# A stick-breaking mixer: running sums as two split products, scores issued two pairs ahead

## The chip, the core and the metric

One core of one Trainium2 chip runs the whole step. It has five engines that run side by side, each through its own program in order, and wait for each other by semaphores: TensorE (PE in the profile; its weight loads are PEld), VectorE (DVE), ScalarE (ACT), GpSimd (POOL) and SyncE (SP, whose queue issues the DMAs). TensorE writes to PSUM (here eight banks of 512 columns), the others read it there. The metric is device time in microseconds (us), the median over runs.

## What is computed

One inference step of a trunk of four layers for 288 tokens (256 of a prompt, 32 of a sample with 128 tokens of history). Layer 1's token mixer is the stick-breaking attention, and only this layer is touched. For each of 16 heads of width 64, cut to what matters:

```python
z = jnp.einsum('bqhd,bkhd->bhqk', qb, kb) * SB_SCALE
before = jnp.arange(nk)[None, :] < tq[:, None]
log_fail = jnp.where(before, jax.nn.log_sigmoid(-z), 0.0)
rest = lax.cumsum(log_fail, axis=3, reverse=True) - log_fail
att = jnp.where(before, jnp.exp(jax.nn.log_sigmoid(z) + rest), 0.0)
outs.append(jnp.einsum('bhqk,bkhd->bqhd', att, vb))
```

So each attention weight needs a running sum over the later keys of softplus(z), which is -log_sigmoid(-z).

## The kernel before, in words

The trunk's matrix products (nearly all of the time) are done in a split format: each operand is written as a head (rounded to `float32r`, a format that TensorE takes in one pass) plus a remainder (the difference, rounded too), and three products head x head, head x remainder, remainder x head are summed. `WHI`/`WLO` are the two parts of a weight tile, `HH`/`HL` and `XGH`/`XGL` those of activations. ScalarE writes the heads, VectorE the remainders.

The stick-breaking mixer is written by hand, as one function `sb_mix` on each of TensorE, ScalarE and VectorE. It goes over eight pairs of heads, s = 0 to 7. Keys stand on the partitions, queries in the columns; a head's columns are 448 (`SBW`): 256 queries on the first 128 keys, 128 queries on the next 128, and 32 columns each for the sample's old and new keys. For a pair s:

- TensorE, `scores(s)`: products of `BQ` with `BK`, `BKP` in full precision into the bank pair 2(s mod 3), then four split-format products of `IDENTR` and `BMASKR` that add a large negative number where a key is masked. It signals `bz_done`.
- ScalarE (L786 to L788): `BE` = log(1 + exp(-|z|)) in three passes, then `be_out`. `BE` has two buffers, so it waits for the sums of s-2.
- VectorE (L1293): `BE` += max(z, 0), which completes softplus(z); then `bsp_out`.
- TensorE, `sums(s)`: adds to the scores in the bank the running sum of `BE` over the keys, as a product with `BTRI` (a triangle of -1, and a block of -1 for the keys that stand in another group), three products for each of the two heads, in full precision; then `bs_done`.
- VectorE (L1289): `BATT` = min(bank, 0), then `bt_out`, which frees the bank pair.
- ScalarE (L795): `BATT` = exp(`BATT`); then `batt_out`.
- TensorE, `outputs(s)`: products of `BATT` with the values `BVT`, `BVP` into bank 6 or 7; then `bo_done`.
- ScalarE (L802) copies that bank to the head `HH`, VectorE (L1298) writes the remainder `HL`, for the output projection `bo` that follows.

The order on each engine is that of the loop in its `sb_mix`. TensorE's turn s has sums(s-1), outputs(s-2), scores(s+1). ScalarE's has the three passes of s, exp of s-1, HH of s-2. VectorE's has the minimum of s-1, the softplus of s, HL of s-2. Around the loop `tokens(x)` transposes keys and values for the outputs to memory (`BVT`, `BKT`), in banks that the loop uses at other times. The projection starts behind the last of them, and needs its weights split into `WHI`, `WLO`; four such tiles are split ahead.

Of the kernel before, what the change touches and what calls it, by code (L numbers as in the profile page):

```python
# [15 lines left out]
T = TP + TS  # L16
# [10 lines left out]
P = 128  # L27
# [79 lines left out]
def hybrid_trunk_kernel(nc, d, o):  # L107

    ctx = ExitStack()
    with ctx:  # L110
# [3 lines left out]
        def at(name, shape, offset, dt=F32):  # L114
            return nc.alloc_sbuf_tensor_at(name, shape, dt, offset=offset)
# [84 lines left out]
        IDENTR = at("IDENTR", [P, P], o_mix + DB * BLK + 12288 + 5120 + 20 * SBW, F32R)  # L200
        BTRI = at("BTRI", [P, 2, P], o_mix + DB * BLK + 12288 + 4096 + 20 * SBW)
        assert DB * BLK + 12288 + 4096 + 20 * SBW + 1536 <= 32 * BLK
        oa = o_h + 8 * BLK
        BV = at("BV", [P, DB, T], oa)
        BVT = at("BVT", [P, 3, D], oa + DB * BLK)
# [54 lines left out]
        def sem(name):  # L260
            return ctx.enter_context(nc.semaphore(name))
# [37 lines left out]
            sem(n) for n in ("cvs_done", "cvs_out", "cvs_dma", "nst_done", "nst_out", "nst_dma", "m_out", "m_dma")]  # L299

        b_in, bxp_done, bxp_out, b_dma, bpad = [sem(n) for n in ("b_in", "bxp_done", "bxp_out", "b_dma", "bpad")]
        bmask_out = sem("bmask_out")
        bz_done, be_out, bsp_out, bs_done, bt_out, batt_out, bo_done, bo_hi, bo_lo = [
            sem(n) for n in ("bz_done", "be_out", "bsp_out", "bs_done", "bt_out", "batt_out", "bo_done", "bo_hi",
                             "bo_lo")]

        c_in, css_q, css_out, cpast_done, cpast_out, krot_done, kro_out, cstat_done, cv_out, cy_out, cs_out_q = [
            sem(n) for n in ("c_in", "css_q", "css_out", "cpast_done", "cpast_out", "krot_done", "kro_out",
                             "cstat_done", "cv_out", "cy_out", "q_scale_out")]
        cq_hi, cq_lo, ckv_out, ck_hi, ck_lo, uq_out, kn_out, msk_in, msk_out = [  # L310
            sem(n) for n in ("cq_hi", "cq_lo", "ckv_out", "ck_hi", "ck_lo", "uq_out", "kn_out", "msk_in", "msk_out")]
# [285 lines left out]
        def _(act):  # L597
# [167 lines left out]
            def sb_mix(i):  # L765

                def tokens(x):
                    act.wait_ge(bxp_done, x + 1)
                    if x < 2:
                        act.activation(BKP[:, 4 * x:4 * x + 4, :], PS[:, 2 + x, :].rearrange("p (b t) -> p b t", b=4),  # L770
                                       ACT.Copy).then_inc(bxp_out, 1)
                    else:
                        kv, y = divmod(x - 2, 6)
                        tb, half = divmod(y, 2)
                        n = TBS[tb][2]
                        act.activation((BVT, BKT)[kv][0:n, tb, 512 * half:512 * (half + 1)],
                                       PS[0:n, SB_BANK[x], :], ACT.Copy).then_inc(bxp_out, 1)

                for x in range(2):
                    tokens(x)  # L780
                for s in range(BH // 2 + 2):
                    if s < BH // 2:
                        act.wait_ge(bz_done, s + 1)
                        if s >= 2:
                            act.wait_ge(bs_done, s - 1)
                        link(act.activation(BE[:, s % 2], PS[:, 2 * (s % 3):2 * (s % 3) + 2, 0:SBW], ACT.Abs))  # L786
                        link(act.activation(BE[:, s % 2], BE[:, s % 2], ACT.Exp, scale=-1.0))
                        act.activation(BE[:, s % 2], BE[:, s % 2], ACT.Ln, bias=1.0).then_inc(be_out, 1)  # L788
                    if s < 2:
                        for x in (2, 3, 4, 5) if s == 0 else (6, 7):  # L790
                            tokens(x)
                    t = s - 1
                    if 0 <= t < BH // 2:
                        act.wait_ge(bt_out, t + 1)
                        act.activation(BATT[:, t % 2], BATT[:, t % 2], ACT.Exp).then_inc(batt_out, 1)  # L795
                    if s >= 7:
                        tokens(2 * s - 6)
                        tokens(2 * s - 5)
                    t = s - 2
                    if t >= 0:  # L800
                        act.wait_ge(bo_done, t + 1)
                        act.activation(HH[:, t, :], PS[:, 6 + t % 2, 0:T], ACT.Copy).then_inc(bo_hi, 1)  # L802

            def mla_cq_hi(i):
                act.wait_ge(group_out, ST["dq", i].g1)
# [145 lines left out]
        def _(dve):  # L951
# [325 lines left out]
            def sb_mix(i, evac_last):  # L1277
                dve.wait_ge(b_in, 16 * 5)
                dve.tensor_copy(IDENTR[:], IDENT[:])
                dve.tensor_scalar(BMASKR[:], BMASK[:], -1.0, 2.0 ** 100, ALU.add, ALU.mult).then_inc(bmask_out, 1)  # L1280
                evac_last()
                for s in range(BH // 2 + 2):
                    z = PS[:, 2 * (s % 3):2 * (s % 3) + 2, 0:SBW]
                    t = s - 1
                    if 0 <= t < BH // 2:
                        dve.wait_ge(bs_done, t + 1)
                        if t >= 2:
                            dve.wait_ge(bo_done, t - 1)
                        dve.tensor_scalar(BATT[:, t % 2], PS[:, 2 * (t % 3):2 * (t % 3) + 2, 0:SBW], 0.0, None,  # L1289
                                          ALU.min).then_inc(bt_out, 1)  # L1290
                    if s < BH // 2:
                        dve.wait_ge(be_out, s + 1)
                        dve.scalar_tensor_tensor(BE[:, s % 2], z, 0.0, BE[:, s % 2], ALU.max, ALU.add) \  # L1293
                           .then_inc(bsp_out, 1)
                    t = s - 2
                    if t >= 0:
                        dve.wait_ge(bo_hi, t + 1)
                        dve.tensor_tensor(HL[:, t, :], PS[:, 6 + t % 2, 0:T], HH[:, t, :].bitcast(F32),  # L1298
                                          ALU.subtract).then_inc(bo_lo, 1)
# [210 lines left out]
        def _(pool):  # L1510
# [25 lines left out]
            for i in range(DEPTH):  # L1536
# [28 lines left out]
                elif i % 3 == 1:  # L1565

                    pool.wait_ge(group_out, ST["bqkv", i].g0 + 1)
                    pool.memset(BK[:, :, T:384], 0.0).then_inc(bpad, 1)
                    res = ST["bo", i]
                else:  # L1570
                    pool.wait_ge(group_out, ST["dq", i].g1)
                    link(pool.tensor_tensor(CSQ[:], CQF[:], CQF[:], ALU.mult))
                    link(pool.tensor_tensor(CSQ[:, 0, :], CSQ[:, 0, :], CSQ[:, 1, :], ALU.add))
                    pool.tensor_tensor(CSS[:, 0, :], CSQ[:, 0, :], CSQ[:, 2, :], ALU.add).then_inc(css_q, 1)
                    pool.wait_ge(css_q, 1)
# [7 lines left out]
                    pool.wait_ge(css_out, 1)  # L1583
# [9 lines left out]
        def _(pe):  # L1593
# [248 lines left out]
            def sb_mix(i):  # L1842
# [32 lines left out]
                    ins.then_inc(bz_done, 1)  # L1875

                def sums(s):
                    pe.wait_ge(bsp_out, s + 1)
                    for a in range(2):
                        z, sp_ = PS[:, 2 * (s % 3) + a, :], BE[:, s % 2, a, :]  # L1880
                        mm(z[:, 0:SBW], BTRI[:, 0, :], sp_, False, True, skip_group_check=True)
                        mm(z[:, 128:256], BTRI[:, 1, :], sp_[:, 256:384], False, True, skip_group_check=True)
                        ins = mm(z[:, 384:416], BTRI[:, 1, :], sp_[:, 416:448], False, True, skip_group_check=True)
                    ins.then_inc(bs_done, 1)

                def outputs(s):
# [28 lines left out]
                for s in range(1, BH // 2 + 2):  # L1915
                    if s - 1 < BH // 2:
                        sums(s - 1)
                    if s == 1:
                        tokens(6)
                        tokens(7)  # L1920
                    if s >= 7:
                        if s == 7:
                            pe.wait_ge(bt_out, 6)
                        tokens(2 * s - 6)
                        tokens(2 * s - 5)
                    if 2 <= s < BH // 2 + 1:
                        outputs(s - 2)
                    if s + 1 < BH // 2:
                        scores(s + 1)
                pe.wait_ge(bt_out, 8)  # L1930

                def ready(k):
# [51 lines left out]
            def mla_up(i):  # L1984
                st = ST["uq", i]

                def key_rope():
# [5 lines left out]
                    pe.wait_ge(css_q, 1)  # L1993
# [15 lines left out]
                for c in range(12):  # L2009
# [7 lines left out]
                    if c == 1:  # L2017
                        key_rope()
                    if c == 3:
                        pe.wait_ge(css_out, 1)  # L2020
# [253 lines left out]
```

## Time and profile before

| what | value |
|---|---|
| median of three runs | 1922.34 us (1919.23 to 1925.59) |
| the profiled execution's own time | 1925.8 us |
| its span, from the first to the last instruction | 1924.0 us |
| TensorE busy | 1821.0 us, 95% |
| VectorE busy | 1148.3 us, 60% |
| ScalarE busy | 864.4 us, 45% |
| chain that ended last | 87% on TensorE, 8% on VectorE, 3% on ScalarE |

The stick-breaking loop lies between about 693 and 742 us of the span, a fortieth of it. A busy share over the whole span is a mean over stages with different limits, so the rows below are taken from that stretch. In a timeline row the time in brackets is how long the engine had been idle before it, and who released it; rows of the same form that follow each other are merged, with their count behind the x. A full-precision product appears as two matmuls. A matmul's recorded length includes the way through the array, so the time that it takes from its neighbours is read from start to start.

### The profile page before, as it was taken

The page shows a single profiled execution, that of the slowest core. Times are in us where ns is not written, and L with a number is a line of the kernel's source. Part 1 is how long each engine was busy: PE and PEld are TensorE (multiplying, and loading weights), DVE is VectorE, ACT ScalarE, POOL GpSimd, SP SyncE. Part 2 cuts the span into 40 slices and gives each one's busy share as a digit, 9 for nine tenths or more (in the row PEclk, how much of TensorE's full clock was granted, in tenths as well). Part 3 has the DMA queues.
Part 4 walks back from the last instruction along what each step waited for, and adds up shares of the span by engine and source line. Part 5 has one row for each costly group of instructions (what it writes and reads, how often), then busy time and mean ns, then how long its engine had stood idle before and what let it go on. Part 6 is the DMA issues. An engine that isn't in the chain of part 4 may idle for free.

```text
span 1924.0 us, 34719 instructions
## 1 busy us (share of the span) xinstructions
PE 1821.0 (95%) x13562; PEld 1677.8 (87%) x13562; DVE 1148.3 (60%) x1843; ACT 864.4 (45%) x1454; POOL 177.9 (9%) x121
## 2 busy tenths in 40 slices
PE   5999898899999999999999999999999898999996
PEld 4999754699999988999987799999999653999995
DVE  5886445566655545655566676556886455566553
ACT  2665311255544465554444555444654311355432
POOL 2000113020010001100120010011000132110011
PEclk9999998899999999999999999999999999999998
DMA  4565322445555533555533155554565223555551
GB/s 130 156 166 169 122 82 99 137 146 172 165 163 173 164 123 104 159 167 165 166 113 108 56 156 163 168 167 144 165 175 169 83 88 110 166 159 161 172 164 58
DMA packets 155869, 272.98 MB, mean 142 GB/s; under 512 B 22677, under 2 KB 28258, under 8 KB 155754
## 3 DMA queue, kind: packets, MB, share of 16 engines
q1 hardware_dynamic: 155754, 271.37, 45.2%
q8 instruction: 82, 1.34, 0.3%
q14 instruction: 33, 0.27, 0.0%
HBM read 250.55 MB, written 20.78 MB: 141 GB/s over the span
## 4 chain that ended last, share of the span: by engine, by line
PE 87%; DVE 8%; ACT 3%; issue 1%; SPq 1%; POOL 1%; DMA 0%; POOLq 0%; ACTq 0%; DVEq 0%
PE PS L1595 85%; PE PS L1600 2%; DVE WLO L974 1%; DVE QT L1246 1%; SPq L352 1%; DVE QT L1251 1%; ACT PB L875 1%; DVE C L1208 0%; DVE BST L1185 0%; DVE XGL L993 0%; DVE TMP L1482 0%; POOL SQ L1526 0%; ACT TMP L926 0%; DVE NT L999 0%; DVE NV L1005 0%
## 5 line engine op out<-in xcount | busy, mean ns | idle before, releaser
L974 DVE TENSOR_TENSOR WLO<-RAWT,WHI 128x512 fp32r<-128x512 f32 (+1 forms) x904 | 644.8, 730 | 505.3 <-ACT WHI L620 503.4
L620 ACT ACTIVATE WHI<-RAWT 128x512 fp32r<-128x512 f32 (+1 forms) x904 | 554.2, 626 | 665.5 <-PE PS L1595 664.9
L1595 PE MATMUL PS<-XGH,WHI 128*128 128x288 f32 x1776 | 527.2, 297 | 17.3 <-DVE WLO L974 17.2
L1595 PE MATMUL PS<-HH,WHI 128*128 128x288 f32 (+1 forms) x1792 | 530.0, 296 | 10.5 <-DVE HL L1273 10.5
L1595 PE MATMUL PS<-HH,WLO 128*128 128x288 f32 (+1 forms) x1792 | 530.8, 296 | 0.0
L1595 PE MATMUL PS<-HL,WHI 128*128 128x288 f32 (+1 forms) x1792 | 529.8, 296 | 0.0
L1595 PE MATMUL PS<-XGH,WLO 128*128 128x288 f32 x1776 | 524.7, 295 | 0.0
L1595 PE MATMUL PS<-XGL,WHI 128*128 128x288 f32 x1776 | 523.8, 295 | 0.0
L1595 PEld LDWEIGHTS PS<-XGH,WHI 128*128 128x128 f32 x1776 | 333.4, 188 | 23.2 <-DVE WLO L974 16.1
L1595 PEld LDWEIGHTS PS<-HH,WHI 128*128 128x128 f32 x1792 | 338.3, 189 | 13.7 <-ACT NST L763 13.5
L1595 PEld LDWEIGHTS PS<-HL,WHI 128*128 128x128 f32 x1792 | 338.3, 189 | 0.0
L1595 PEld LDWEIGHTS PS<-HH,WLO 128*128 128x128 f32 x1792 | 338.2, 189 | 0.0
L1595 PEld LDWEIGHTS PS<-XGL,WHI 128*128 128x128 f32 x1776 | 333.4, 188 | 0.2
L1595 PEld LDWEIGHTS PS<-XGH,WLO 128*128 128x128 f32 x1776 | 333.4, 188 | 0.2
L1526 POOL TENSOR_TENSOR SQ<-X 128x1152 f32<-128x1152 f32 x18 | 44.6, 2479 | 1203.9 <-DVE X L986 745.8
L1548 POOL TENSOR_TENSOR SX<-HH,HL 128x1024 f32<-128x1024 f32 x8 | 24.6, 3078 | 502.8 <-PE PS L1595 387.7
L1595 PE MATMUL PS<-VTOK,KG 128*128 128x512 f32 x128 | 65.1, 633 | 0.0
L926 ACT ACTIVATE TMP<-TMP 128x1152 f32<-128x1152 f32 x32 | 37.4, 1168 | 32.9 <-DVE TMP L1482 32.9
L1482 DVE SCALAR_TENSOR_TENSOR TMP<-PS,RSTD 128x1152 f32<-128x1152 f32 x32 | 43.4, 1358 | 6.8 <-PE PS L1595 6.7
L1595 PEld LDWEIGHTS PS<-VTOK,KG 128*128 128x128 f32 x128 | 22.7, 198 | 24.7 <-issue 24.6
L634 ACT ACTIVATE XGH<-X,COLS 128x288 fp32r<-128x288 f32 x64 | 29.1, 525 | 33.2 <-DVE X L1021 22.5
L1040 DVE SCALAR_TENSOR_TENSOR CV__88<-TMPX,COLS,CV__88 128x291 f32<-128x291 f32 x96 | 43.6, 517 | 0.0
(331 smaller groups left out, 1482.2 us busy)
## 6 DMA issues: line engine op xcount, KB each, us to landing
RAWT<-in_w_ff_dram SPq DMA_DIRECT2D x256, 512.0 KB, 3.7
RAWT<-in_a_w_up_dram SPq DMA_DIRECT2D x64, 512.0 KB, 3.8
RAWT<-in_a_w_down_dram SPq DMA_DIRECT2D x32, 512.0 KB, 3.7
RAWT<-in_b_w_qkv_dram SPq DMA_DIRECT2D x24, 512.0 KB, 3.8
RAWT<-in_a_w_q_dram SPq DMA_DIRECT2D x16, 512.0 KB, 3.7
RAWT<-in_a_w_k_dram SPq DMA_DIRECT2D x16, 512.0 KB, 3.8
RAWT<-in_a_w_v_dram SPq DMA_DIRECT2D x16, 512.0 KB, 3.9
C<-in_state_mlstm_C_dram SPq DMA_DIRECT2D x8, 1024.0 KB, 5.5
```

The source lines that it names most:

```text
L352: sp.dma_start(out, in_).then_inc(s, 16)
L620: act.activation(hi, raw, ACT.Copy).then_inc(weight_hi, 1)
L634: ins = act.activation(XGH[:, f, :], X[:, f, :], ACT.Copy, scale=COLS[:, gain(nu) + f:gain(nu) + f + 1])
L875: ins = act.activation(PB[:, p % 3, a, k0:k0 + n], PS[:, b0 + a, k0:k0 + n], ACT.Exp, bias=c[:, 1, a, x:x + 1], scale=CVQ[:, 4, x:x + 1], ...
L926: act.activation(TMP[:], TMP[:], ACT.Square).then_inc(h_sq, 1)
L974: dve.tensor_tensor(lo, raw, hi, ALU.subtract).then_inc(weight_lo, 1)
L1040: ins = dve.scalar_tensor_tensor(CV_[:, a, 0:291], TMPX[:, a, j:j + 291], COLS[:, w0:w0 + 1], CV_[:, a, 0:291], ALU.mult, ALU.add)
L1482: dve.scalar_tensor_tensor(TMP[:], PS[:, 4 * b:4 * b + 4, 0:T], 0.0, over4(RSTD[:]), ALU.max, ALU.mult).then_inc(group_out, 1)
L1526: link(pool.tensor_tensor(SQ[:], x, x, ALU.mult))
L1548: link(pool.tensor_tensor(SX[:, :, 0:TP], HH[:, H4, 0:TP].bitcast(F32), HL[:, H4, 0:TP].bitcast(F32), ALU.add))
L1595: return pe.matmul(out, lhsT, rhs, start=start, stop=stop, **kw)
L1600: return pe.transpose(out, in_, IDENT[0:n, 0:n])
```

## The change

In `sb_mix`, four things, and one beside it:

- VectorE writes `BE` as a head `BEH` (a copy that rounds, L1298 of the new kernel) and a remainder `BEL` (the difference, L1300). The three steps wait for each other. `BTRI` is rounded in place to `BTRIR` once (its values 0 and -1 are exact).
- `sums` becomes two halves: the head half waits for `bsp_hi`, the remainder half for `bsp_out`. Each has three products per head, in the split format.
- TensorE's turn s issues scores(s+2) in place of scores(s+1); the first turn issues scores 2 and 3.
- On ScalarE HH of s-2 stands ahead of exp of s-1 and of the token copies.
- In the latent-attention stage a semaphore (`css_q`) is replaced by counting another to two.

```diff
+        BTRIR = at("BTRIR", [P, 2, P], o_mix + DB * BLK + 12288 + 4096 + 20 * SBW, F32R)
+        BEH = at("BEH", [P, 2, 2, SBW], o_xg, F32R)
+        BEL = at("BEL", [P, 2, 2, SBW], o_xg + 16 * SBW, F32R)
...
+                    t = s - 2
+                    if t >= 0:
+                        act.wait_ge(bo_done, t + 1)
+                        act.activation(HH[:, t, :], PS[:, 6 + t % 2, 0:T], ACT.Copy).then_inc(bo_hi, 1)
                     t = s - 1
                     if 0 <= t < BH // 2:
                         act.wait_ge(bt_out, t + 1)
...
                     if s >= 7:
                         tokens(2 * s - 6)
                         tokens(2 * s - 5)
-                    t = s - 2
-                    if t >= 0:
-                        act.wait_ge(bo_done, t + 1)
-                        act.activation(HH[:, t, :], PS[:, 6 + t % 2, 0:T], ACT.Copy).then_inc(bo_hi, 1)
...
                 dve.tensor_copy(IDENTR[:], IDENT[:])
+                dve.tensor_copy(BTRIR[:], BTRI[:])
...
-                        dve.scalar_tensor_tensor(BE[:, s % 2], z, 0.0, BE[:, s % 2], ALU.max, ALU.add) \
+                        link(dve.scalar_tensor_tensor(BE[:, s % 2], z, 0.0, BE[:, s % 2], ALU.max, ALU.add))
+                        dve.tensor_copy(BEH[:, s % 2], BE[:, s % 2]).then_inc(bsp_hi, 1)
+                        dve.wait_ge(bsp_hi, s + 1)
+                        dve.tensor_tensor(BEL[:, s % 2], BE[:, s % 2], BEH[:, s % 2].bitcast(F32), ALU.subtract) \
                            .then_inc(bsp_out, 1)
...
                 def sums(s):
-                    pe.wait_ge(bsp_out, s + 1)
-                    for a in range(2):
-                        z, sp_ = PS[:, 2 * (s % 3) + a, :], BE[:, s % 2, a, :]
-                        mm(z[:, 0:SBW], BTRI[:, 0, :], sp_, False, True, skip_group_check=True)
...
+                    for ready, sp2, last in ((bsp_hi, BEH, False), (bsp_out, BEL, True)):
+                        pe.wait_ge(ready, s + 1)
+                        for a in range(2):
+                            z, sp_ = PS[:, 2 * (s % 3) + a, :], sp2[:, s % 2, a, :]
+                            mm(z[:, 0:SBW], BTRIR[:, 0, :], sp_, False, True, skip_group_check=True)
...
-                    if s + 1 < BH // 2:
-                        scores(s + 1)
+                    for t in (2, 3) if s == 1 else (s + 2,):
+                        if t < BH // 2:
+                            if t == 2:
+                                pe.wait_ge(bxp_out, 4)
+                            scores(t)
```

On TensorE, behind sums(0): the two token groups, then scores (rows on BQ, BK, BKP and BMASKR) and what comes next. Before:

```order
L1600 MATMUL PS<-IDENT,BV 32x128 x8
L1595 MATMUL PS<-BQ,BK 128x256 x2
L1595 MATMUL PS<-BQ,BK 128x128 x2
L1595 MATMUL PS<-BQ,BK 128x32 x2
L1595 MATMUL PS<-BQ,BKP 128x32 x2
L1595 MATMUL PS<-BMASKR,IDENTR 128x2x128
L1595 MATMUL PS<-BMASKR,IDENTR 128x32
L1595 MATMUL PS<-BMASKR,IDENTR 128x2x128
L1595 MATMUL PS<-BMASKR,IDENTR 128x32
L1595 MATMUL PS<-BE,BTRI 128x448
L1595 MATMUL PS<-BE,BTRI 128x128
L1595 MATMUL PS<-BE,BTRI 128x32
```

The same place in the changed kernel:

```order
L1607 MATMUL PS<-IDENT,BV 32x128 x8
L1602 MATMUL PS<-BQ,BK 128x256 x2
L1602 MATMUL PS<-BQ,BK 128x128 x2
L1602 MATMUL PS<-BQ,BK 128x32 x2
L1602 MATMUL PS<-BQ,BKP 128x32 x2
L1602 MATMUL PS<-BMASKR,IDENTR 128x2x128
L1602 MATMUL PS<-BMASKR,IDENTR 128x32
L1602 MATMUL PS<-BMASKR,IDENTR 128x2x128
L1602 MATMUL PS<-BMASKR,IDENTR 128x32
L1602 MATMUL PS<-BQ,BK 128x256 x2
L1602 MATMUL PS<-BQ,BK 128x128 x2
L1602 MATMUL PS<-BQ,BK 128x32 x2
```

Behind scores(2) stood sums(1); now scores(3) stand there, and sums(1) behind them, six products on BEH and then six on BEL.

On VectorE, one turn in the middle of the loop (BATT is the minimum, the first BE row the softplus). Before:

```order
L1289 TENSOR_SCALAR BATT<-PS 128x896
L1293 SCALAR_TENSOR_TENSOR BE<-PS,BE 128x896
L1298 TENSOR_TENSOR HL<-PS,HH 128x288
L1289 TENSOR_SCALAR BATT<-PS 128x896
L1293 SCALAR_TENSOR_TENSOR BE<-PS,BE 128x896
```

After:

```order
L1293 TENSOR_SCALAR BATT<-PS 128x896
L1297 SCALAR_TENSOR_TENSOR BE<-PS,BE 128x896
L1298 CAST BEH<-BE 128x896
L1300 TENSOR_TENSOR BEL<-BE,BEH 128x896
L1305 TENSOR_TENSOR HL<-PS,HH 128x288
L1293 TENSOR_SCALAR BATT<-PS 128x896
```

Two operations of full width come between the softplus of a pair and the minimum that follows.

On ScalarE, one turn (three passes on BE, then the exponential BATT and the copy HH). Before:

```order
L786 ACTIVATE BE<-PS 128x896
L787 ACTIVATE BE<-BE 128x896
L788 ACTIVATE BE<-BE 128x896
L795 ACTIVATE BATT<-BATT 128x896
L802 ACTIVATE HH<-PS 128x288
```

After:

```order
L789 ACTIVATE BE<-PS 128x896
L790 ACTIVATE BE<-BE 128x896
L791 ACTIVATE BE<-BE 128x896
L798 ACTIVATE HH<-PS 128x288
L802 ACTIVATE BATT<-BATT 128x896
```

The copy HH of pair s-2 has moved ahead of the exponential of pair s-1.

## Rows read from the trace of the kernel before

**Rows 1.** windows 695 to 746 us: span; PE, PEld, DVE, ACT, POOL busy; clock; DMA share
```profile
695.00:746.00 51.00, 49.71 (x437) 39.76 (x436) 20.96 (x25) 38.72 (x53) 0.00 (x0) 1.00 0.10 35
```

**Rows 2.** chain that ended last, in order of time: start us, us, what
```profile
702.59 30.77 PE PS L1595 x272
```

**Rows 3.** timeline of one pair: start us, us, engine, line, form [idle before, releaser]
```profile
709.53 2.56 PE L1595 MATMUL PS<-BE,BTRI 128*128 128x448 f32 x12
...
709.72 0.92 ACT L786 ACTIVATE BE<-PS 128x896 f32<-128x896 f32 x1 [0.53 <-PE PS L1595]
...
711.65 0.95 ACT L788 ACTIVATE BE<-BE 128x896 f32<-128x896 f32 x1
...
712.02 0.87 PE L1595 MATMUL PS<-BATT,BVT 128*64 128x256 f32 x8
...
712.13 1.09 DVE L1289 TENSOR_SCALAR BATT<-PS 128x896 f32<-128x896 f32 x1 [2.44 <-PE PS L1595]
...
713.14 1.08 DVE L1293 SCALAR_TENSOR_TENSOR BE<-PS,BE 128x896 f32<-128x896 f32 x1
...
713.14 1.07 PE L1595 MATMUL PS<-BQ,BK 64*128 64x256 f32 x12
...
713.25 0.95 ACT L795 ACTIVATE BATT<-BATT 128x896 f32<-128x896 f32 x1 [0.66 <-DVE BATT L1289]
...
714.11 0.39 ACT L802 ACTIVATE HH<-PS 128x288 fp32r<-128x288 f32 x1
...
714.36 0.63 PE L1595 MATMUL PS<-BMASKR,IDENTR 128*128 128x256 f32 x4
...
714.53 0.46 DVE L1298 TENSOR_TENSOR HL<-PS,HH 128x288 fp32r<-128x288 f32 x1 [0.32 <-ACT HH L802]
...
714.85 2.56 PE L1595 MATMUL PS<-BE,BTRI 128*128 128x448 f32 x12
```

**Rows 4.** waits between 692 and 746 us: total us, times, longest
```profile
ACT BE L786 <- PE PS L1595: 3.7, 6, 1.1
```

**Rows 5.** timeline at the start of the stage
```profile
694.88 1.96 PE L1600 MATMUL PS<-IDENT,BV 128*128 128x128 f32 x16
...
697.99 1.09 DVE L1293 SCALAR_TENSOR_TENSOR BE<-PS,BE 128x896 f32<-128x896 f32 x1 [4.06 <-ACT BE L788]
...
701.55 1.04 PE L1600 MATMUL PS<-IDENT,BV 128*32 128x128 f32 x8
```

**Rows 6.** timeline at the end of the stage
```profile
735.53 2.58 PE L1595 MATMUL PS<-BE,BTRI 128*128 128x448 f32 x12 [0.15 <-DVE BE L1293]
...
739.27 0.95 ACT L795 ACTIVATE BATT<-BATT 128x896 f32<-128x896 f32 x1 [2.54 <-DVE BATT L1289]
...
740.13 1.06 ACT L776 ACTIVATE BKT<-PS 128x512 f32<-128x512 f32 x2
...
741.61 0.38 PE L1595 MATMUL PS<-HH,WHI 128*128 128x288 f32 x1
```

**Rows 7.** groups by form on VectorE: xcount | busy us, mean ns | idle before
```profile
L1279 DVE CAST IDENTR<-IDENT 128x128 fp32r<-128x128 f32 x1 | 0.2, 221 | 0.0
...
L1280 DVE TENSOR_SCALAR BMASKR<-BMASK 128x448 fp32r<-128x448 f32 x1 | 0.4, 386 | 0.0
...
L1379 DVE TENSOR_TENSOR CKL<-CKV,CKH 128x832 fp32r<-128x832 f32 x1 | 1.0, 1020 | 0.0
```

**Rows 8.** timeline of TensorE at two products of 416 columns
```profile
1018.55 0.35 PE L1595 MATMUL PS<-CKL,WHI 128*128 128x416 f32 x1
...
1018.73 0.35 PE L1595 MATMUL PS<-CKH,WLO 128*128 128x416 f32 x1
```

**Rows 9.** the latent-attention stretch: windows row, then timeline rows of eight products
```profile
1050.00:1061.80 11.80, 10.59 (x70) 6.90 (x72) 6.86 (x20) 6.53 (x27) 0.00 (x0) 0.57 0.01 2
...
1053.11 1.65 PE L1595 MATMUL PS<-KN,QN 64*128 64x128 f32 x8
...
1061.44 0.93 PE L1595 MATMUL PS<-KN,QN 64*128 64x128 f32 x8
```

More of the change, by code:

```diff
@@ L301, in hybrid_trunk_kernel @@
         b_in, bxp_done, bxp_out, b_dma, bpad = [sem(n) for n in ("b_in", "bxp_done", "bxp_out", "b_dma", "bpad")]
-        bmask_out = sem("bmask_out")
+        bmask_out, bsp_hi = sem("bmask_out"), sem("bsp_hi")
         bz_done, be_out, bsp_out, bs_done, bt_out, batt_out, bo_done, bo_hi, bo_lo = [
@@ L305, in hybrid_trunk_kernel @@
                              "bo_lo")]
-        c_in, css_q, css_out, cpast_done, cpast_out, krot_done, kro_out, cstat_done, cv_out, cy_out, cs_out_q = [
-            sem(n) for n in ("c_in", "css_q", "css_out", "cpast_done", "cpast_out", "krot_done", "kro_out",
+        c_in, css_out, cpast_done, cpast_out, krot_done, kro_out, cstat_done, cv_out, cy_out, cs_out_q = [
+            sem(n) for n in ("c_in", "css_out", "cpast_done", "cpast_out", "krot_done", "kro_out",
                              "cstat_done", "cv_out", "cy_out", "q_scale_out")]
@@ L1573, in _ @@
                     link(pool.tensor_tensor(CSQ[:, 0, :], CSQ[:, 0, :], CSQ[:, 1, :], ALU.add))
-                    pool.tensor_tensor(CSS[:, 0, :], CSQ[:, 0, :], CSQ[:, 2, :], ALU.add).then_inc(css_q, 1)
-                    pool.wait_ge(css_q, 1)
+                    pool.tensor_tensor(CSS[:, 0, :], CSQ[:, 0, :], CSQ[:, 2, :], ALU.add).then_inc(css_out, 1)
+                    pool.wait_ge(css_out, 1)
                     pool.memset(MSKF[:], 0.0).then_inc(msk_in, 1)
@@ L1582, in _ @@
                     pool.tensor_tensor(CSS[:, 1, :], CSQ[:, 0, :], CSQ[:, 1, :], ALU.add).then_inc(css_out, 1)
-                    pool.wait_ge(css_out, 1)
+                    pool.wait_ge(css_out, 2)
                     res = ST["co", i]
@@ L1877, in sums @@
                 def sums(s):
-                    pe.wait_ge(bsp_out, s + 1)
-                    for a in range(2):
-                        z, sp_ = PS[:, 2 * (s % 3) + a, :], BE[:, s % 2, a, :]
-                        mm(z[:, 0:SBW], BTRI[:, 0, :], sp_, False, True, skip_group_check=True)
-                        mm(z[:, 128:256], BTRI[:, 1, :], sp_[:, 256:384], False, True, skip_group_check=True)
-                        ins = mm(z[:, 384:416], BTRI[:, 1, :], sp_[:, 416:448], False, True, skip_group_check=True)
+                    for ready, sp2, last in ((bsp_hi, BEH, False), (bsp_out, BEL, True)):
[3 more added lines that the diff above has]
+                            mm(z[:, 0:SBW], BTRIR[:, 0, :], sp_, False, True, skip_group_check=True)
+                            mm(z[:, 128:256], BTRIR[:, 1, :], sp_[:, 256:384], False, True, skip_group_check=True)
+                            ins = mm(z[:, 384:416], BTRIR[:, 1, :], sp_[:, 416:448], False, True,
+                                     skip_group_check=True)
                     ins.then_inc(bs_done, 1)
@@ L1992, in key_rope @@
                     mm(PS[:, 7, 0:T], KPERM[:, 1, :], CKR_[:])
-                    pe.wait_ge(css_q, 1)
+                    pe.wait_ge(css_out, 1)
                     for tb in range(2):
@@ L2019, in mla_up @@
                     if c == 3:
-                        pe.wait_ge(css_out, 1)
+                        pe.wait_ge(css_out, 2)
                         pe.wait_ge(kro_out, 1)
```

## The prediction

> **What bounds the kernel now.** Read first the busy time by stretch: in the stick-breaking stretch TensorE is busy 49.71 of 51.00 us, ScalarE 38.72 and VectorE 20.96, at the full granted clock [rows 1]. Then the chain of waits: it stays on TensorE for 30.77 us without a break, through six of the eight head pairs [rows 2]. So the middle of this stage is TensorE's work, end to end, and everything outside the stage is left as it is. Last, the timeline of one pair [rows 3], which gives the cycle. Sums start at 709.53, outputs at 712.02, the next scores at 713.14, their mask products at 714.36, and the next sums at 714.85. That is 2.49 + 1.12 + 1.22 + 0.49 = 5.32 us per pair, with no gap. ScalarE works 709.72 to 712.60, then 713.25 to 714.50 (2.88 + 0.86 + 0.39 = 4.13 us) and waits for scores and for VectorE; those waits for scores add up to 3.7 us in the stage [rows 4]. VectorE has about 2.5 us of work per pair and waits 2.44 us for the sums [rows 3].
>
> The profiled execution took 1925.8 us for a span of 1924.0, 1.8 us lying around it; the median of the runs is 1922.34, 3.5 us lower. I work out a difference in the stage and add it to both.
>
> **The change part by part.**
>
> *Sums as head and remainder products.* Removed per pair: six products in full precision, which the trace records as twelve matmuls and 2.49 us. Added: twelve matmuls in the split format, six on BEH and six on BEL. A split-format product of 416 columns follows its neighbour by 0.18 us [rows 8]; for 448 I take 0.20. The narrow ones (128 and 32 columns) are not shown in this form at 128; the four mask products, two of 256 and two of 32 columns, take 0.49 us together, 0.12 each [rows 3], and I take 0.12. One half is then 2 x (0.20 + 0.12 + 0.12) = 0.88, both 1.76 us. Bounds: 0.80 a half if narrow ones come closer together than the mask products; 1.07 if a product of 128 columns costs 0.21, the mean of the removed passes. TensorE needs 1.76 + 1.12 + 1.71 = 4.59 us per pair, down 0.73.
>
> The Trainium skill (FP8 and Floating Point Precision, TensorE Precision Notes) has true FP32 as four passes through the array and reduced-precision FP32 as a single truncated read; by that rule two products cost half of 2.49, 1.25 us, 0.62 a half. The trace shows two recorded matmuls per full-precision product, and none that would let 128 columns be told; the sum by this rule is given with the rival that it feeds.
>
> *What VectorE gets.* Per pair a cast BEH<-BE and a difference BEL, each behind a wait for its predecessor. The cast is not in the trace at this size: 128 elements took 0.221 us, a one-input operation on 448 took 0.386 [rows 7], so 0.000516 us per element, and 896 give 0.62. From above: at the rate of the two-input difference it would be 1.09. From below: 0.50, if the constant part shrinks. The difference CKL on 832 elements took 1.020 us [rows 7]; 896 give 1.09, with 0.1 either way, as this row is nearly of the size. I take 0.62 and 1.09, the nearest rows.
>
> *The loop that is left.* VectorE takes its work in program order: minimum of pair s-1 (L1289, BATT), then the three steps of pair s. The minimum waits for the remainder sums of s-1; the remainder sums of s wait for the difference of s. So from one remainder start to the next: product 0.88, passing to VectorE 0.15, minimum until the next may start 1.01, sum BE 1.08 and hand-over 0.04, cast 0.62 and 0.03, difference 1.09 and 0.05. That is 4.95 us. It is longer than TensorE's 4.59 and ScalarE's 4.13, so this loop sets the pace: 0.37 us per pair less than 5.32. Before, the same loop was 2.60 + 1.01 + 1.12, about 4.7, hidden under TensorE.
>
> *Scores two pairs ahead.* Scores of s+2 go into the bank pair of s-1, so they wait for the minimum of s-1, which ends about when outputs(s-2) end; they are then early by a pair. That takes away ScalarE's wait for scores, but ScalarE is not what the loop runs through, so I count it as nothing in the middle. At the start it costs: scores(2) and scores(3) both stand before sums(1).
>
> *Start.* The first sum BE (L1293) ends at 699.08 [rows 5], where the sums used to start. Now the cast ends at 699.74, the difference at 700.87, the first remainder sums run 700.87 to 701.75. TensorE then does two token groups (0.97, the row at 701.55 without the last one's way out) and two scores of 1.71 each, to 706.14. The head half of pair 1 is ready by 704.68 (minimum until 702.91, then 1.12 and 0.65), so sums(1) start at 706.14 and the remainder half at 707.02. The scores inserted here are what delays them.
>
> *Middle and tail.* Six loops of 4.95 bring the remainder sums of pair 7 to 736.72, ending 737.60. Then two token groups (738.57) and outputs(6) (739.69). On ScalarE HH of pair 6 now stands ahead of the exponential of pair 7: that exponential could start at 738.9, when its minimum is done, but HH waits for outputs(6) and ends at 740.1, so it runs to 741.0. Before, it ran right behind its minimum, at 739.27 [rows 6]. The two BKT copies behind it (0.53 each by the row) end at 742.1, the last token group is through at 742.6, and the output projection starts there: 741.61 before [rows 6], 742.6 after, **+1.0 us**. Split up: to the end of the last sums 38.94 us before (699.08 to 735.53 + 2.49 [rows 6]) and 38.52 after, -0.4, since the start eats most of what six shorter loops give; from there to the projection 3.6 before and 5.0 after, +1.4.
>
> *At nothing.* The cast BTRIR (0.29 by the same line through two rows) comes ahead of the BV evacuation; TensorE's transposes of BV start at 694.88, and VectorE had been done 4.06 us before 697.99, at 693.93 [rows 5], so 0.95 us covers it; without that cover it is 0.3. One semaphore of the latent-attention stage is dropped and another counted to two: same instants. The projection's weight split resumes on ScalarE about 2 us later (the shift, and two BKT copies that now stand behind the last HH); the four tiles split ahead of the stage cover it, and without them it would cost those 2 us. After it TensorE works without gaps, so the shift is carried whole.
>
> **Rivals.**
> 1. *The loop is longer:* the cast runs at one element per cycle (1.09). For: the largest one-input operation that writes this format is half its size. Against: 448 elements in 0.386 us is already faster than that rate. Seven times 0.47 gives +3.3, in all +4.3: 1926.6. With 1.07 a half on top about +6.5.
> 2. *The loop is shorter and TensorE or its equal sets the pace:* 4.59 to 4.7 us. For: the pieces of 0.15 and 0.05 are hand-overs that I rounded up. Six times -0.3 and a little at the start: -1.0 in all, 1921.3. By the four-pass rule of the Trainium skill (FP8 and Floating Point Precision) the loop would be 4.69, the same place.
> 3. *Slower, the clock:* TensorE now has gaps in each pair (0.36 of 4.95 us) and streams for less of the time, and the granted clock falls to 1.2 GHz here. For: in the latent-attention stretch, with TensorE busy 10.59 of 11.80 us, the mean granted clock is 0.57 [rows 9], and eight products of the same form took 1.65 us there against 0.93 at the full 2.4 GHz [rows 9], 1.77 times. Against: this stretch kept 1.00 with 97% busy [rows 1]. Price: TensorE's 4.59 becomes 8.1 us per pair, 3.2 over the loop; a fall as long as that stretch holds 1.5 pairs, +4.7. One fall at the start and one at the tail: +9.4 + 1.0, 1932.7. It decides from one fall of 12 us on. The Trainium skill (TensorE: Matmul & The Clock Gate, A second HAM failure mode) says that short idle times between groups of matmuls, with PSUM banks cycling, make the clock go back and forth; the trace agrees in the latent-attention stretch (0.57) and not in this one (1.00).
> 4. *The lookahead does not look ahead:* three bank pairs are all in use, so scores(s+2) wait for the minimum of s-1 and only change places with idle time. That is inside the forecast; were it the other way, and ScalarE's 3.7 us of waits the gain, the time would be 1922.34 + 1.0 - 3.7 = 1919.6.
>
> **How the numbers follow.** Forecast (+1.0, own range -0.8 to +3): 0.66. Rival 1: 0.14. Rivals 2 and 4: 0.12. Rival 3: 0.08. The likeliest is 1922.34 + 1.0 = 1923.3 (1926.8 for an execution like the profiled one). The three runs before lie within 3.3 us of their median; 0.3% is 5.8 us, about what a measurement can tell from no change. The range takes in rival 4 with some of that spread below, rival 1 with its worse end above, and leaves out most of rival 3: 1917.5 to 1929. Faster by over 0.3% has only the spread and no mechanism: 0.03. Slower: 0.07 of rival 3 and 0.02 of rival 1's end, 0.09. Within: 0.88.
>
> **What would show it.** Right: two halves of six split products of about 0.9 us each, remainder starts 4.9 to 5.0 us apart, VectorE's idle time before the minimum near 1 us, scores never waited for by ScalarE, the projection's first product 42 to 45 us behind the end of the first BE sum (42.53 before), the clock at 1.00 there. Wrong in a step: a cast of 1.0 us or more, six split products above 1.07 us, pairs at 4.6 us or below, a granted clock under 1.00 between 695 and 746 us, or a first weight split of the projection that TensorE waits for.

## The result: 0.2% slower, and a granted clock that falls in the stage

The changed kernel took 1924.06 us (median of 20 runs, 1921.96 to 1929.05), the kernel before 1919.61 us on the same chip (20 runs): ratio 1.0022, 95% interval 1.0013 to 1.0030. That is 4.5 us where the forecast was 1.0, inside the 0.3% called no change and inside the range. Of the forecast time, 1923.3 us, it is 0.8 off, which is luck: the kernel before is 2.7 us faster over the 20 runs than over the three of them that the forecast started from, and the step is 3.5 us larger than forecast. The profiled execution took 1927.45 us, span 1925.7.

First the windows of the changed kernel, over the stretch of [rows 1] and then over parts of it (same columns).

```profile
695.00:746.00 51.00, 46.45 (x384) 40.20 (x384) 31.85 (x38) 32.22 (x43) 0.00 (x0) 0.87 0.10 35
685.00:697.50 12.50, 11.23 (x100) 10.45 (x100) 6.10 (x9) 9.40 (x15) 0.00 (x0) 1.00 0.08 30
697.50:701.00 3.50, 3.50 (x24) 2.63 (x22) 3.43 (x4) 2.70 (x4) 0.00 (x0) 0.51 0.14 55
701.00:727.50 26.50, 24.79 (x248) 21.95 (x246) 19.28 (x24) 19.77 (x25) 0.00 (x0) 1.00 0.18 59
727.50:734.50 7.00, 6.43 (x32) 5.54 (x32) 5.07 (x7) 2.86 (x4) 0.00 (x0) 0.56 0.00 0
734.50:743.00 8.50, 6.66 (x59) 5.62 (x56) 2.72 (x4) 4.45 (x8) 0.00 (x0) 0.90 0.01 2
```

VectorE's work rose from 20.96 us [rows 1] to 31.85, ScalarE is busy for 32.22 in place of 38.72, and the granted clock, 1.00 throughout before, is 0.87: two stretches of 0.51 and 0.56, the 1.2 GHz level, and a third that begins at 741.9. The first sum BE ends at 694.59 (693.50 + 1.09, the first row below) and the projection starts at 741.89 (a row further down), so the stage is 47.30 us, against 42.53 before and 43.5 forecast.

```profile
693.50 1.09 DVE L1297 SCALAR_TENSOR_TENSOR BE<-PS,BE 128x896 f32<-128x896 f32 x1 [3.85 <-ACT BE L791]
```

The chain of waits in the middle, where [rows 2] had one unbroken piece of TensorE:

```profile
705.29 1.09 DVE BATT L1293
706.38 1.01 DVE BE L1297
...
707.41 0.64 DVE BEH L1298
...
708.07 1.10 DVE BEL L1300
...
709.22 1.04 PE PS L1602 x6
...
710.29 1.09 DVE BATT L1293
```

The chain is now the loop through VectorE that the prediction drew, and it comes round in 5.00 us (705.29 to 710.29; forecast 4.95, before 5.32). The two new VectorE operations in the groups by form of 694 to 745 us (as [rows 7]):

```profile
L1300 DVE TENSOR_TENSOR BEL<-BE,BEH 128x896 fp32r<-128x896 f32 x8 | 8.7, 1093 | 0.3
...
L1298 DVE CAST BEH<-BE 128x896 fp32r<-128x896 f32 x8 | 5.0, 627 | 0.3
```

Forecast were 1.09 and 0.62 us. The waits between 692 and 748 us:

```profile
ACT HH L798 <- PE PS L1602: 17.1, 8, 4.9
DVE BATT L1293 <- PE PS L1602: 10.8, 8, 3.9
...
ACT BE L789 <- PE PS L1602: 1.3, 1, 1.3
```

ScalarE's waits for scores went from 3.7 us [rows 4] to one of 1.3, so the lookahead does look ahead; what ScalarE no longer waits for there, it waits for at HH (17.1 us). TensorE's timeline at both ends (as [rows 5, 6]), with four rows of the middle:

```profile
695.31 1.02 PE L1602 MATMUL PS<-BEH,BTRIR 128*128 128x448 f32 x6 [1.16 <-DVE BEH L1298]
696.44 1.03 PE L1602 MATMUL PS<-BEL,BTRIR 128*128 128x448 f32 x6
697.31 1.69 PE L1607 MATMUL PS<-IDENT,BV 128*32 128x128 f32 x8
698.93 1.92 PE L1602 MATMUL PS<-BQ,BK 64*128 64x256 f32 x12
...
703.39 1.01 PE L1602 MATMUL PS<-BEH,BTRIR 128*128 128x448 f32 x6
704.25 1.01 PE L1602 MATMUL PS<-BEL,BTRIR 128*128 128x448 f32 x6
...
709.22 1.03 PE L1602 MATMUL PS<-BEL,BTRIR 128*128 128x448 f32 x6
710.18 0.87 PE L1602 MATMUL PS<-BATT,BVT 128*64 128x256 f32 x8
...
728.07 1.63 PE L1602 MATMUL PS<-BEH,BTRIR 128*128 128x448 f32 x6 [1.72 <-DVE BEH L1298]
729.54 1.76 PE L1602 MATMUL PS<-BEL,BTRIR 128*128 128x448 f32 x6
...
735.93 1.00 PE L1602 MATMUL PS<-BEL,BTRIR 128*128 128x448 f32 x6
...
741.04 1.18 PE L1607 MATMUL PS<-IDENT,BK 128*32 128x128 f32 x8 [1.84 <-ACT BKT L779]
741.89 0.56 PE L1602 MATMUL PS<-HH,WHI 128*128 128x288 f32 x1
742.25 0.44 PE L1602 MATMUL PS<-HL,WHI 128*128 128x288 f32 x1
742.50 0.44 PE L1602 MATMUL PS<-HH,WLO 128*128 128x288 f32 x1
```

Three times TensorE stood idle for over 1 us (the brackets: 1.16, 1.72 and 1.84 us, twice for BEH, once for BKT), and soon after it works more slowly, at the granted clock of about 0.5: the same twelve score products take 1.92 us in place of 1.07 [rows 3], six sum products 1.63 and 1.76 in place of 1.00. The third stretch falls on the projection, whose products follow each other by 0.25 us there. In the middle, 701.00 to 727.50, TensorE was busy for 24.79 of 26.50 us, and the clock stayed at 1.00.

### The profile page after: what moved, and what is told of

Read it like the earlier page. It is cut to its first block, busy times and chain, and to the rows that moved or that the text cites. A ratio compares the mean times of both kernels' runs of the same rounds, so it can differ in the third digit from the quotient of the medians.

```text
span 1925.7 us, 34736 instructions
## 1 busy us (share of the span) xinstructions
PE 1818.7 (94%) x13562; PEld 1681.5 (87%) x13562; DVE 1161.1 (60%) x1860; ACT 864.2 (45%) x1454; POOL 177.9 (9%) x121
## 4 chain that ended last, share of the span: by engine, by line
PE 85%; DVE 9%; ACT 3%; issue 1%; SPq 1%; POOL 1%; DMA 0%; POOLq 0%; ACTq 0%; DVEq 0%
PE PS L1602 83%; PE PS L1607 2%; DVE WLO L977 1%; DVE QT L1249 1%; SPq L355 1%; DVE QT L1254 1%; ACT PB L878 1%; DVE C L1211 0%; DVE XGL L996 0%; DVE BST L1188 0%; DVE BE L1297 0%; DVE BEL L1300 0%; DVE TMP L1489 0%; DVE BATT L1293 0%; POOL SQ L1533 0%
```

## Theories, and the experiments that tell them apart

Theory 1: the sum is right (stage 43.5 to 44 us), and the rest of the stage is the granted clock, which falls because TensorE now has idle times. Theory 2: the loop itself is worse than summed, at its start and end, and the clock changes little. Theory 3: for the total, a few us of shift move where the clock falls in later stages, whatever the stage does. The stage is the time from the end of the first BE sum to the projection's first product, read from each run's profiled execution; the ratio comes from the timed runs. Where a kernel has added mask products, they only fill time: they add the mask once more to a bank where that changes nothing that is read.

| run | stage, us | stretches at 1.2 GHz from the first sum to the projection's first products | its profiled execution, us | ratio to before, 95% |
|---|---|---|---|---|
| before, three profiled executions | 42.53 to 42.54 | 0 | 1925.8, 1918.5, 1919.6 | 1 |
| after, e8_after, e12_after | 47.30, 47.62, 47.62 | 3 each | 1927.5, 1923.5, 1923.1 | 1.0022 (1.0013 to 1.0030); 1.0013 (1.0003 to 1.0023) |
| e1_fill, e9_fill | 43.74, 43.74 | 0 | 1920.3, 1922.0 | 1.0022 (1.0012 to 1.0033); 1.0024 (1.0016 to 1.0033) |
| e2_split | 42.54 | 1 | 1919.9 | 1.0007 (0.9998 to 1.0016) |
| e3_ahead | 45.51 | 0 | 1920.6 | 1.0014 (1.0005 to 1.0023) |
| e4_ends | 40.87 | 0 | 1922.3 | 1.0005 (0.9996 to 1.0014) |
| e5_delay | 43.81 | 0 | 1920.7 | 0.9999 (0.9988 to 1.0011) |
| e6_delay | 44.29 | 0 | 1923.4 | 1.0012 (1.0003 to 1.0021) |
| e7_ends_delay | 42.62 | 0 | 1920.5 | 1.0000 (0.9988 to 1.0012) |

**e1_fill: TensorE's idle times filled.** The changed kernel with 38 such mask products where TensorE was idle: in the order of the cut, 9 behind scores(1), 14 ahead of the last token groups, 9 behind outputs(4) and 6 behind outputs(5); `fill(b0, n)` issues n of them into banks b0 and b0 + 1. The signal that pair 7's scores are done comes behind the third of these, so ScalarE starts on them later, not earlier.

```diff
-                    ins.then_inc(bz_done, 1)
+                    if s == 1:
+                        ins = fill(2, 9)
+                    if s < 7:
+                        ins.then_inc(bz_done, 1)
...
+                        if s == 9:
+                            fill(0, 14)
...
+                    if s == 6:
+                        fill(2, 9).then_inc(bz_done, 1)
+                    if s == 7:
+                        pe.wait_ge(bt_out, 7)
+                        fill(0, 6)
```

> The changed kernel with extra mask products (256 columns, split format, 0.12 us each) put only where TensorE sat idle: 9 behind scores(1), 9 behind outputs(4), 6 behind outputs(5), 14 ahead of the last token groups. They add a large negative number once more where a key is masked, or write banks that are done with. The stage is measured from the end of the first BE sum to the projection's first product: 42.53 us before, 47.30 changed. Theory 1 (the granted clock): the falls at 697, 728 and 742 us go, the clock is 1.00 through the stage, its length comes to 43.5 to 44, and the ratio to the kernel before to 1.000 to 1.001. Theory 2 (the chain of waits alone makes the loss, the falls are beside the point): the length stays near 47 us and the ratio near 1.002.

Its windows, and then its timeline: TensorE at the first and at another filled place, and the two ends of the stage (693.12 + 1.09 to 737.95):

```profile
695.00:746.00 51.00, 49.69 (x456) 44.29 (x457) 34.44 (x42) 34.92 (x50) 0.00 (x0) 1.00 0.13 45
```

```profile
693.12 1.09 DVE L1297 SCALAR_TENSOR_TENSOR BE<-PS,BE 128x896 f32<-128x896 f32 x1 [3.85 <-ACT BE L791]
...
693.82 1.11 PE L1602 MATMUL PS<-BMASKR,IDENTR 128*128 128x256 f32 x8
694.93 1.03 PE L1602 MATMUL PS<-BEH,BTRIR 128*128 128x448 f32 x6
...
724.26 1.34 PE L1602 MATMUL PS<-BMASKR,IDENTR 128*128 128x256 f32 x9
726.05 1.02 PE L1602 MATMUL PS<-BEH,BTRIR 128*128 128x448 f32 x6 [0.45 <-DVE BEH L1298]
...
737.95 0.38 PE L1602 MATMUL PS<-HH,WHI 128*128 128x288 f32 x1
```

More work, less time: the clock stays at 1.00, so TensorE gets through 72 more recorded products in these 51 us (added ones and more of the projection's), and the stage is 43.74 us, 0.2 from the hand sum. Theory 2 falls. But the total's ratio did not move, where theory 1 expected 1.000 to 1.001; that is the matter of e9 to e12.

**e2_split and e3_ahead: each half of the change alone.** In e2 the sums are split, while scores stay one pair ahead and HH behind the exponential. In e3 scores run two ahead and HH goes first, while the sums stay in full precision on BE (`FULL` lists the pairs for which they do, here all eight).

```diff
e2:
-                    for t in (2, 3) if s == 1 else (s + 2,):
...
+                    if s + 1 < BH // 2:
+                        scores(s + 1)
e3:
+FULL = tuple(range(8))
...
-                    for ready, sp2, last in ((bsp_hi, BEH, False), (bsp_out, BEL, True)):
...
+                    for ready, n, sp2 in ((bsp_out, s + 1, BE),) if s in FULL else \
+                            ((bsp_hi, hi, BEH), (bsp_out, s + 1, BEL)):
```

> One part alone: the sums as head and remainder products; scores one pair ahead and the order of HH as before. By the durations, with the clock at 1.00: first remainder sums 1.8 us later, then seven loops of 5.0 in place of 5.3, no insertion at the start, the tail as before: stage 41.4 us, 1.1 shorter than before, ratio 0.9994. Theory 1: TensorE has the same idle times at start and tail as in the changed kernel and some fall of the clock is likely (each 3.4 us at half clock costs about 1.5), so 41.4 to 45, ratio 0.9994 to 1.001. Theory 2: 41.4 to 42.

> The other part alone: scores two pairs ahead and HH ahead of the exponential, with the sums in full precision as before. By the durations: the inserted scores(3) put sums(1) 1.7 us later, the middle stays at 5.3 to 5.4 per pair, HH ahead of the exponential costs about 1.3 in the tail: stage 45.5 us, 3 longer than before, ratio 1.0015. Theory 1: TensorE stays busy with the full-precision sums, so the clock stays at 1.00. Theory 2 expects the same length and says nothing on the clock.

TensorE's timeline at e2's first sums, and then e3's end of the stage:

```profile
694.80 1.02 PE L1602 MATMUL PS<-BEH,BTRIR 128*128 128x448 f32 x6 [1.17 <-DVE BEH L1298]
695.92 1.11 PE L1602 MATMUL PS<-BEL,BTRIR 128*128 128x448 f32 x6
696.88 1.89 PE L1607 MATMUL PS<-IDENT,BV 128*32 128x128 f32 x8
698.70 1.75 PE L1602 MATMUL PS<-BQ,BK 64*128 64x256 f32 x12
```

```profile
739.12 1.10 PE L1612 MATMUL PS<-IDENT,BK 128*32 128x128 f32 x8 [1.83 <-ACT BKT L780]
739.98 0.38 PE L1607 MATMUL PS<-HH,WHI 128*128 128x288 f32 x1
```

e2 has the first fall, behind the same idle time (1.17 us) as the changed kernel, and not the other two; it is 1.1 us over the 41.4 expected without a fall. e3 is 45.51 us at full clock, as expected to 0.01. It waits 1.83 us ahead of its last token group, as the changed kernel does, and keeps its clock: that idle time alone is not enough. So the first fall comes with the split, and the later two only where both halves stand together. The idle times go with that in part: at the second place it is 1.72 us in the changed kernel, 1.06 in e3 and 0.78 in e2; at the third 1.84, 1.83 and 0.59.

**e4_ends: split products for pairs 1 to 6 alone.** Pairs 0 and 7 in full precision, scores one ahead, HH as before: theory 1's own proposal, without the wait for BEH at the start.

```diff
+FULL = (0, 7)
...
+                    for ready, n, sp2 in ((bsp_out, s + 1, BE),) if s in FULL else \
+                            ((bsp_hi, hi, BEH), (bsp_out, s + 1, BEL)):
```

> The split sums for pairs 1 to 6 only, pairs 0 and 7 in full precision, scores one pair ahead and HH as before. By the durations: no cast and difference ahead of the first sums and of the last ones, so the stage is 41.0 us, 1.5 shorter than before, ratio 0.9992. Theory 1: fewer idle times of TensorE at both ends than with the split for all pairs, so fewer falls of the clock than there. Theory 2: 41 us whatever the clock.

Its windows, and the start of its sums:

```profile
695.00:746.00 51.00, 48.96 (x449) 42.25 (x448) 32.21 (x39) 39.31 (x54) 0.00 (x0) 1.00 0.11 36
```

```profile
698.99 2.58 PE L1607 MATMUL PS<-BE,BTRIR 128*128 128x448 f32 x12 [0.51 <-DVE BE L1298]
```

Stage 40.87 us, 0.13 from what was expected and 1.66 shorter than before, at full clock: without the costs at the start and the tail, the shorter pairs in the middle show. Yet the ratio is 1.0005, where 0.9992 was expected. Its profiled execution spent 133.9 us in the front mLSTM mixer, ahead of the stage and with the same instructions, where the first of before spent 134.1 and all others 129.1 to 130.5 (from the first product on QT to the transpose of NOUT).

**e5_delay, e6_delay, e7_ends_delay: a plain shift.** 10 (e5) or 14 (e6, e7) mask products ahead of the projection, in the kernel before (e5, e6) or in e4 (e7): nothing changes but when all later stages run. Theory 4, in what was expected, is that the later stages don't mind, so that the total is a plain sum.

```diff
+                for j in range(10):
+                    diag = PS[:, j % 2, :].rearrange("p (d c) -> p d c", d=2)[:, :, 0:P]
+                    mm(diag, IDENTR[:], BMASKR[:, 0:P].unsqueeze(1).to_broadcast([P, 2, P]), False, True,
+                       skip_group_check=True)
```

> The kernel before, with 10 extra mask products (0.12 us each) right ahead of the output projection, so that all that follows starts 1.2 us later and TensorE stays busy; nothing else differs. Theory 3 (a shift of the later stages moves where the granted clock falls in them): the time rises by clearly more than the 1.2 us, by 2.5 to 4.5 like the filled kernel's 4.2 for a stage 1.2 us longer, with a mean granted clock near 0.978 or 0.979 (0.980 before). Theory 4 (later stages don't mind): +1.2 us, ratio 1.0006, and a mean clock of 0.980.

> The same with 14 extra mask products, 1.7 us of delay. Theory 3: more than 1.7 us by a different amount than with 1.2, and another mean clock; by the kernel with split sums for pairs 1 to 6, whose stage is 1.7 us shorter and whose clock is 0.9775, I expect about +3.5 us. Theory 4: +1.7 us, ratio 1.0009, clock 0.980.

> Split sums for pairs 1 to 6 with scores one ahead and HH as before (stage 1.7 us shorter), plus the same 14 extra mask products ahead of the projection, so that what follows starts where it does in the kernel before. Theory 3: the added work costs nothing or even pays, as the later stages get the clock that they have in the kernel before: ratio 1.000 (0.9995 to 1.0005), mean clock 0.980, against 1.0005 and 0.9775 without the delay. Theory 4: 1.7 us slower than without it, ratio 1.0014.

**e8_after: the changed kernel once more, beside them.** No edit.

> The changed kernel once more, for a second profile on this chip. Theory 1: the clock falls inside the stage again (at least one fall between the first BE sum and the projection, stage 45 us or longer), and the ratio is 1.0015 to 1.003. Theory 2: the same ratio, with or without falls there.

The stages came as built: +1.28 us for e5 and +1.76 for e6 against before, +1.75 for e7 against e4. The totals don't decide. e5's -0.2 us (interval -2.3 to +2.1) contradicts the 2.5 to 4.5 that theory 3 expected and admits the plain 1.3. e6's +2.3 (0.6 to 4.0) admits both the plain 1.8 and theory 3's 3.5; its mean granted clock, 0.9774 over 11 runs against 0.9790 beside it, is what theory 3 expected (e5's is 0.9790 in both). e7 came at 1.0000, as theory 3 expected, but its stage is as long as that of before (42.62 and 42.53), so a plain sum gives the same. Of all versions, the total lies above what the stage alone would give in e1 and e9 (+1.2 us, intervals from 2.3 and 3.1) and in e4 (-1.7, interval from -0.8), and below it in the changed kernel (+6.3 with the projection, see below; intervals up to 5.8 and 4.4); for the others the interval admits it.

Theory 3 is not shown as a rule for the total, but at one place the clock does follow the shift. Ahead of the latent-attention mixer, near 984 us, stands a fall of 3.4 us in the profiled executions of e1, e4, e5, e6 and in that of e9, whose stages are 40.9 us or 43.7 to 44.3 us; in the nine others, with stages of 42.5 to 42.6 or 45.5 to 47.6, stands none. TensorE's idle time for POOL just ahead of it is 1.80 to 1.83 us in all of them. That idle time and the windows behind it in e5, then at the same instructions in e7:

```profile
982.98 0.76 PE L1595 MATMUL PS<-SSUM,ONES 128*128 128x144 f32 x4 [1.81 <-POOL SSUM L1532]
...
983.90:987.40 3.50, 3.50 (x17) 3.10 (x16) 2.41 (x5) 1.33 (x3) 0.00 (x0) 0.52 0.21 58
```

```profile
981.83 0.76 PE L1607 MATMUL PS<-SSUM,ONES 128*128 128x144 f32 x4 [1.81 <-POOL SSUM L1544]
...
982.75:986.25 3.50, 3.42 (x26) 2.88 (x24) 2.41 (x5) 1.22 (x3) 0.00 (x0) 1.00 0.21 57
```

So the same instructions behind the same idle time run at either clock, and which one goes with the length of the stage. Why is not shown, and most of these versions were profiled once. e8 has the three falls again, at the same places to 0.4 us, counted from the end of the first BE sum; its ratio, 1.0013, is a little under the 1.0015 expected.

**e9_fill and, unchanged, e10_before, e11_before, e12_after: where the filled version's gain stays.** No further edit.

> The filled version once more, to see whether the filler keeps the clock reliably and what its total does. If the granted clock is what lengthened the stage of the changed kernel (47.3 and 47.6 us in two profiled executions), the stage is again 43.5 to 44.0 us here with no fall inside it. If the first filled profile was a lucky one, a fall of 3.4 us or more stands in the stage again and it is 45 us or longer. Total: if a clean stage counts in the total, the ratio is 0.999 to 1.001; if the falls that the stage no longer has come in later stretches, it stays at 1.001 to 1.003, as in the first timing (1.0022).

> The kernel before once more, unchanged, for one profiled execution. Its stage should again be 42.5 us with the clock at 1.00. What is open is the rest: the first profiled execution was 1925.8 us, 6 us over the median of its timed runs, with 134.1 us in the front mLSTM mixer and 51.3 us in the latent-attention mixer. If these are where its executions differ, this one shows shorter ones (129 to 130.5 us, 48.3 to 50 us) and a time near 1919 us; if they belong to this program, they come again and the time is near 1925 us.

> The same kernel and the same look once more: a second sample of where its clock falls. Stage 42.5 us at full clock; the front mLSTM mixer and the latent-attention mixer at either of the lengths named for the run ahead of it.

> The changed kernel for a third profiled execution. If the falls of the clock in its stage come in every execution, the stage is again 47 to 48 us with falls near 697, 728 and 742 us; if two out of two was chance, it is nearer the hand sum of 43.5 us.

The fill keeps the clock both times, and both times the total stays 0.2% above before. Windows of three of them: the stage and the projection, then in the last two the latent-attention mixer and the last mLSTM mixer, each between the same instructions. First the kernel before (e10), then the changed kernel (e12), then the kernel before (e11):

```profile
695.30:737.80 42.50, 41.69 (x360) 32.48 (x361) 18.53 (x22) 32.94 (x45) 0.00 (x0) 1.00 0.12 41
737.80:764.70 26.90, 26.90 (x212) 26.51 (x210) 16.08 (x23) 12.26 (x22) 5.38 (x3) 1.00 0.54 180
```

```profile
693.70:741.30 47.60, 42.70 (x361) 36.70 (x361) 32.22 (x38) 32.63 (x44) 0.00 (x0) 0.89 0.10 37
741.30:769.40 28.10, 28.10 (x211) 27.71 (x210) 15.69 (x22) 12.25 (x22) 5.38 (x3) 0.95 0.51 174
...
1040.40:1088.80 48.40, 42.65 (x433) 30.63 (x434) 32.20 (x85) 28.37 (x100) 0.00 (x0) 1.00 0.08 24
1499.90:1629.30 129.40, 112.87 (x799) 65.01 (x799) 68.90 (x176) 29.13 (x56) 31.69 (x22) 0.94 0.25 90
```

```profile
1034.20:1083.70 49.50, 44.01 (x431) 31.59 (x432) 32.19 (x85) 28.37 (x100) 0.00 (x0) 0.97 0.08 23
1495.00:1625.20 130.20, 114.26 (x799) 65.32 (x796) 68.22 (x176) 29.11 (x56) 31.70 (x22) 0.93 0.25 90
```

Stage and projection together are 6.3 us longer than before (5.1 and 1.2). Between e11 and e12 the span grew by only 3.5 us, as the changed kernel's execution had the clock at 1.00 in the latent-attention mixer (-1.1 us), and lost less in the last mLSTM mixer (-0.8) and in the rest of the last layer (-0.6). With e9 it is the other way round: against e12 it gains 5.1 in stage and projection, and loses 1.7 in the latent-attention mixer, 1.4 in the front mLSTM mixer and 1 elsewhere, in the end 1.1 us. So in the profiled executions the missing part of the gain is in other stages, in their granted clock. The filled version's timed runs (medians 1923.2 and 1923.5) lie above its two profiled executions (1920.3, the fastest of its 8 runs, and 1922.0). They leave no trace, but each lists its mean granted clock: 0.9785 and 0.9780 on average, against 0.9797 and 0.9802 for the kernel before beside them. Over 1920 us that difference is 2.4 and 4.2 us of lost TensorE time at most (an estimate that takes TensorE to have work throughout); with the 1.2 us of the longer stage it makes 3.6 and 5.4, where the medians differ by 3.9 and 4.3. So a lower clock somewhere goes with the missing gain in the timed runs too. In which stages it falls there is not shown, and what sets where it falls stays open.

## Why the prediction was right, and what it had too small

- **The loop** (4.95): 5.00 us. Cast 0.62 and difference 1.09 came as 0.627 and 1.093, from the nearest rows of [rows 7]. A half of the sums was given 0.88; six products on BEH take 0.86 to the first on BEL where they follow without a wait (703.39 to 704.25), and the remainder half 0.96 to the first of the outputs (709.22 to 710.18). The last is 0.08 more than the sum had, and the hand-overs are a little shorter than it had. The bounds held.
- **Start and tail**, in the filled version, where the clock holds: the minimum of pair 7 begins 39.02 us after the first sum (forecast 38.7: 38.52 to the end of the sums, 0.15 to pass) and the projection 4.72 after that (forecast 4.85). Together +1.2 us in place of +1.0.
- **The parts.** Before to e3 is +2.98 us: its last minimum begins 1.75 later (scores(3) ahead of sums(1)), and from there to the projection it needs 1.2 more (HH ahead of the exponential), where the prediction gave 1.4. e3 to the filled version is -1.77: the split's own gain with both in place.
- **Rivals 1, 2 and 4** did not come: the cast is not 1.09, the loop not 4.7, and ScalarE's waits went and bought nothing.
- **Rival 3, the clock**, is the step that failed, in its weight. It got 0.08, as falls of 12 us each, because "this stretch kept 1.00 with 97% busy". But 97% was the share of the kernel before, and the change takes it away. What came in its place is not what the rival's first reason named: the loop's gaps in the middle (24.79 of 26.50 us busy) left the clock at 1.00, and the falls stand at the start and the tail, where the rival's price had put them, behind single idle times that the prediction did not list, and shorter than it had them. The price by the us was sound: the prediction lost 3.2 of 8.1 us at half clock, and 13.6 us of it (3.4, 6.8, 3.4) would by that cost 5.4; measured are 5.1 (e12 less e9, stage and projection). The Trainium skill (TensorE: Matmul & The Clock Gate, A second HAM failure mode) tells of a kernel with frequent short idle times between groups of matmuls, whose clock goes back and forth; this trace agrees in that the clock of the stage does so behind idle times of 1.16 to 1.84 us, and differs in that the frequent short ones of the middle did not bring it about.
- **The total** came to +4.5 us in the first timing and +2.5 in e8 (1.0013 of 1919.8; 3.3 by the medians), against 6.3 in stage and projection: the rest was given back in other stages. The range held by its width: 1922.34 and the whole 6.3 would be 1928.6, still inside. The small total is no sign that the sum of +1.0 was right for the changed kernel; it holds only where the clock is kept (e1, e9).
- **At nothing**: the projection's weight split is covered (TensorE is busy for 28.10 of 28.10 us there), as said.

## What to carry to other kernels

When a change takes work from the engine that fills a stage, price the idle time that it leaves as a risk to the clock, place by place and not as a mean over the loop (here the middle kept its clock, the start and the tail did not), and look at the granted clock of each stretch first. Redundant matmuls in the idle times are a cheap test: if the stage gets shorter with more work in it, the clock was the cause. A gain of 1 to 2 us in one stage of a kernel whose clock falls elsewhere is not a gain in the total until the timed runs say so, and here they could not tell the one from the other in most versions: e4 is 1.7 us shorter in its stage and not measurably faster.

## What the runs showed of the hardware that was not expected

- The falls sit at the same places in all three profiled executions of the changed kernel, 2.5 to 3.0 us after the end of the first BE sum, then 33 to 34 and 47 us after it, though e3 has an idle time as long as the third one's and no fall. What sets the place is not shown. No execution of before, of the filled version or of e3 to e7 has one there, and e2 has the first alone. Ahead of the first fall TensorE was busy for 11.23 of 12.50 us in the changed kernel and 12.39 of 12.50 in the filled one.
- The same instructions outside the stage took between 129.1 and 134.1 us in the front mLSTM mixer and between 48.3 and 51.4 in the latent-attention mixer, with 15 to 24 and 0 to 10 us of them at 1.2 GHz. These two alone account for 6.7 of the 7.3 us between two profiled executions of the kernel before (1925.8 and 1918.5).
